# Cache pages gathered four at a time and transposed on TensorE

## The chip, the cores and the metric

The kernel runs on the 8 cores of one Trainium2 chip, four to a die. The time is that of one execution in device microseconds, from start to the end of the slowest core. Each core has five engines, each with its own instruction queue in program order: TensorE (PE; loads of its weights are shown apart, PEld), VectorE (DVE), ScalarE (ACT), GpSimd (POOL) and SyncE (SP). They wait for each other on semaphores only. Data come from HBM to SBUF by DMA; TensorE writes to PSUM, eight banks of 128 partitions x 512 fp32.

## The reference

One step of a hybrid decoder layer: retention (RetNet) and latent attention (MLA) side by side on the normed input, joined by sigmoid gates, then an MLP. There is one prompt of 16 + 512 tokens and 8 running sequences with one new token each and a past of 4096 tokens, held in a paged cache: 32 pages of 128 tokens for each sequence, found by `page_table`, with a latent vector `c` of 256 and a rotary key `kr` of 32 for each token. What the change touches is this loop, by sequence:

```python
def mla_keys(c, kr, w_uk, g_kn):
    k_nope = jnp.einsum('bsr,rhd->bshd', c, w_uk)
    k_rope = jnp.broadcast_to(kr[:, :, None, :], ...)
    return rms_norm(jnp.concatenate([k_nope, k_rope], axis=-1), g_kn)
...
    def step(carry, pidx):                      # one page
        m, l, acc = carry
        c = pool_c[pidx]
        kr = pool_kr[pidx]
        s = block_scores(c, kr)                 # q . mla_keys(c, kr) * scale
        m_new = jnp.maximum(m, s.max(axis=-1))
        alpha = jnp.exp(m - m_new)
        p = jnp.exp(s - m_new[..., None])
        acc = alpha[..., None] * acc + jnp.einsum('bhqk,bkr->bhqr', p, c)
        return (m_new, alpha * l + p.sum(axis=-1), acc), None
```

So a page is needed twice: transposed (features on the partitions) to make keys and scores, and as it is (tokens on the partitions) as values for `acc`. Everything is fp32.

## The kernel before

Each core works on a share of the prompt (64 tokens, with two rows for the new token of its own sequence 66 rows, called "own") and decodes that sequence with its 32 pages. No core waits for another.

**fp32 products.** An operand is split into a high part, rounded to the fp32r type, and the low rest; a product is three matmuls, high x high, high x low and low x high: L400, L401, L402 in `three` for the pages, L413, L414, L415 in `tile` for the streamed weights.

**The weight stream.** All large weights go through a ring of SBUF buffers in tiles of 128x2048 fp32 (1 MB): SyncE loads tile g (`fetch`), ScalarE makes the high part (`split_hi`, L171, called `S(g)`), VectorE the low part (`split_lo`, L176, called `L(g)`), TensorE multiplies and gives the buffer free (`ring.used`). A high part takes 1.9 us, a low part 2.3 us.

**The page stage.** Its order is one list, the same on TensorE, ScalarE and VectorE:

```python
    for n in range(8):
        WORK.append(("gate", n))
        for page in range(NPG * n // 8, NPG * (n + 1) // 8):
            WORK.append(("page", page))
            if page % GP == GP - 1:
                WORK.append(("turn", page // GP))
            if page % GP == 1 and page > GP:
                WORK.append(("rope", page // GP - 1))
```

A round is thus: a gate tile (12 matmuls with weights of the stream, own tokens), two pages, "rope" for the four pages before, two pages, "turn". For a page n, `page_t_hi` and `page_t_lo` (four buffers each, `CT_PARTS`) are made from the transposed page by ScalarE (copy, L794) and VectorE (subtraction, L1224), four pages ahead of use; TensorE multiplies them with the absorbed weights (24 matmuls, L400 to L402) into banks 0 to 3, two banks for a page (`pairs[n % 2]`); ScalarE squares the keys (L975, `k_squares`) and copies the unrotated scores (L794, `page_s_nope`), which frees the banks; VectorE sums the squares (L1270, `page_ssq`). "turn" (L637) transposes the rotary keys of four pages, 128x128, into bank 6, ScalarE copies them out (`page_krope_t`); "rope" (L623) multiplies them with the rotated query into bank 7, columns 0 to 31, and VectorE then computes `page_kr` (L1257), a factor (L1260), and adds the rope scores to the others (L1263, `page_s_raw`, signal `raw_done`). In VectorE's order, `page` with n % 4 == 1 is followed by the low part of the next weight, and "rope" comes behind that. On ScalarE the high part stands at the same place. The list `SOFT` follows: scores of the prompt, the last "rope", four more gates. Then come softmax, the values, the output projections and the MLP.

**The gathers.** GpSimd issues them as indirect DMAs (L1483), one page each, 64 in all: 32 from `ct`, which the host has laid out transposed (256 features and 32 rotary keys per row, 1.15 KB), into eight slots `page_t`; 32 from `c` (values, 1 KB rows) into five places, `page_values_x`, `_t`, `_d`, `_z` and `_y`. Eight transposed pages go out when the normed input is transposed (`y_done`), each further one when `page_t_lo` has freed its slot (`ct_lo_done`), with a value page between two of them. GpSimd also copies the rotary keys of four pages together (`kr_pages`, L1535, signal `krp`) and squares them (L1538).

**Ahead of the stage** stand `results(h)` and `new_state(h)` for the four heads of retention: the products of the value weights, and the update of the recurrent state in bank 7 (VectorE's L1213, `state_prev`). `new_state(3)` comes behind gate 0. Bank 6 holds a state product, banks 4 and 5 the results of the heads; the gates use banks 4 and 5 in turn.

## Time and profile before

| | |
|---|---|
| time, median of 3 runs | 441.44 us (436.06 to 447.74) |
| the profiled execution | 430.53 us |
| its span, slowest core (3) | 428.7 us |
| spans of all cores | 416.9 to 428.7 us |
| busy on core 3: PE / DVE / ACT / POOL | 88% / 70% / 53% / 31% |
| DMA on core 3 | 88.61 MB, of it 8.92 MB by GpSimd's gathers |
| last chain: PE / DVE / DMA / unknown / ACT | 58% / 15% / 8% / 6% / 5% |

A span runs from a core's first to its last instruction. The profile is that of one execution on the slowest of its cores; the trace holds all eight. "granted clock" is the share of TensorE's full speed that the throttle gave in a stretch. Idle time of an engine is put down to what ended it; "remote" stands for a releaser that the profile can't name, "issue" for time in which the engine waited for nothing that is shown. Core 3's page stage is the stretch from about 141 to 240 us.

### The profile page before, as it was taken

How to read it: one execution, taken by the hardware profiler on the slowest of the kernel's cores; microseconds unless marked ns; L12 is line 12 of the kernel's file. 1: busy time of each engine (PE TensorE's matmuls, PEld its weight loads, DVE VectorE, ACT ScalarE, POOL GpSimd, SP SyncE). 2: the span in 40 equal slices, each digit the busy share in tenths (PEclk: the TensorE clock that was granted, in tenths of full speed). 3: DMA queues.
4: the chain of work that ended last, by engine and by line, in shares of the span. 5: the costliest groups of instructions: out<-in, count | busy, mean ns of one | idle time of the engine just before them, and what ended most of it. 6: DMA issues, size and time to landing. Idle time of an engine off the chain costs nothing.

```text
span 428.7 us, 5492 instructions; the slowest of 8 cores (416.9 to 428.7 us)
## 1 busy us (share of the span) xinstructions
PE 378.0 (88%) x2072; PEld 272.2 (63%) x2072; DVE 300.7 (70%) x404; ACT 226.5 (53%) x326; POOL 132.4 (31%) x129
## 2 busy tenths in 40 slices
PE   0999876999997899653789999899998899999996
PEld 0999852488895888632678754446654556656653
DVE  3642999998354687630648786875597998888884
ACT  3658382462546675410556424340566777777771
POOL 0030689581185688886131141000000000000000
PEclk9999998999999699785699999999999999999999
DMA  7997255171059966533254125207599899999980
GB/s 207 341 361 270 70 200 196 18 297 50 16 192 308 305 191 213 202 99 109 102 163 129 81 99 196 98 2 294 152 319 326 312 319 328 346 344 338 342 308 25
DMA packets 15884, 88.61 MB, mean 207 GB/s; under 512 B 2908, under 2 KB 3054, under 8 KB 7666
## 3 DMA queue, kind: packets, MB, share of 16 engines
q1 hardware_dynamic: 12786, 79.35, 54.4%
q0 software_dynamic: 3072, 8.92, 7.1%
q8 instruction: 16, 0.26, 0.3%
q14 instruction: 10, 0.08, 0.1%
HBM read 87.30 MB, written 0.95 MB: 206 GB/s over the span
## 4 chain that ended last, share of the span: by engine, by line
PE 58%; DVE 15%; DMA 8%; another core or an unknown queue 6%; ACT 5%; issue 4%; SPq 2%; POOL 0%; ACTq 0%; DVEq 0%
PE pair L413 11%; PE pair L415 10%; PE pair L414 10%; DMA x_tok<-in_x_tok 5%; DVE ring_lo L176 5%; PE pair L400 3%; PE pair L402 3%; PE pair L401 3%; PE pair L679 3%; PE pair L711 2%; PE pair L533 2%; PE pair L650 2%; DMA ring_raw<-in_w_rg 2%; ACT ring_hi L171 2%
## 5 line engine op out<-in xcount | busy, mean ns | idle before, releaser
L176 DVE TENSOR_TENSOR ring_lo<-ring_raw,ring_hi 128x2048 fp32r<-128x2048 f32 (+2 forms) x68 | 152.3, 2248 | 43.4 <-ACT ring_hi L171 38.7
L171 ACT ACTIVATE ring_hi<-ring_raw 128x2048 fp32r<-128x2048 f32 (+2 forms) x68 | 126.3, 1857 | 62.4 <-PE pair L415 42.4
L400 PE MATMUL pair<-wq_hi,page_t_hi 128*128 128x260 f32 x128 | 40.9, 319 | 16.3 <-issue 8.4
L1483 POOL DMA_INDIRECT page_t<-in_ct,page_rows x32 | 34.7, 1085 | 28.9 <-PE pair L535 16.4
L1270 DVE TENSOR_REDUCE page_ssq<-k_squares 128x8 f32<-128x512 f32 x32 | 21.7, 681 | 29.2 <-ACT k_squares L975 21.2
L402 PE MATMUL pair<-wq_lo,page_t_hi 128*128 128x260 f32 x128 | 39.6, 310 | 1.1 <-issue 1.1
L975 ACT ACTIVATE k_squares<-pair 128x512 f32<-128x512 f32 x32 | 19.1, 597 | 40.3 <-remote 23.7
L401 PE MATMUL pair<-wq_hi,page_t_lo 128*128 128x260 f32 x128 | 39.5, 308 | 0.3 <-issue 0.3
L400 PEld LDWEIGHTS pair<-wq_hi,page_t_hi 128*128 128x128 f32 x128 | 27.6, 215 | 18.4 <-issue 17.7
L413 PE MATMUL pair<-ring_hi,own_x_hi 128*66 128x512 f32 (+1 forms) x64 | 26.5, 414 | 3.6 <-DVE ring_lo L176 2.4
L402 PEld LDWEIGHTS pair<-wq_lo,page_t_hi 128*128 128x128 f32 x128 | 27.6, 215 | 1.9 <-issue 1.9
L401 PEld LDWEIGHTS pair<-wq_hi,page_t_lo 128*128 128x128 f32 x128 | 27.7, 216 | 1.0 <-issue 0.6
L413 PE MATMUL pair<-ring_hi,h_t_hi 128*66 128x512 f32 x64 | 25.6, 400 | 2.1 <-DVE h_t_lo L1401 2.1
L1483 POOL DMA_INDIRECT page_values_y<-in_c,page_rows x21 | 24.8, 1180 | 5.7 <-issue 5.7
L413 PE MATMUL pair<-ring_hi,u_t_hi 128*66 128x512 f32 x64 | 25.3, 395 | 0.0
L415 PE MATMUL pair<-ring_lo,own_x_hi 128*66 128x512 f32 (+1 forms) x64 | 25.2, 394 | 0.0
L414 PE MATMUL pair<-ring_hi,own_x_lo 128*66 128x512 f32 (+1 forms) x64 | 25.2, 394 | 0.0
L415 PE MATMUL pair<-ring_lo,h_t_hi 128*66 128x512 f32 x64 | 25.2, 393 | 0.0
L415 PE MATMUL pair<-ring_lo,u_t_hi 128*66 128x512 f32 x64 | 25.1, 393 | 0.0
L414 PE MATMUL pair<-ring_hi,u_t_lo 128*66 128x512 f32 x64 | 25.1, 393 | 0.0
L414 PE MATMUL pair<-ring_hi,h_t_lo 128*66 128x512 f32 x64 | 25.1, 392 | 0.0
L427 PE MATMUL pair<-ring_hi,x_hi 128*128 128x288 f32 (+1 forms) x40 | 12.6, 315 | 10.9 <-DVE x_lo L1073 10.9
(328 smaller groups left out, 853.7 us busy)
## 6 DMA issues: line engine op xcount, KB each, us to landing
ring_raw<-in_w_up SPq DMA_DIRECT2D x16, 1024.0 KB, 8.8
ring_raw<-in_w_down SPq DMA_DIRECT2D x16, 1024.0 KB, 11.5
ring_raw<-in_w_rv SPq DMA_DIRECT2D x4, 1024.0 KB
ring_raw<-in_w_rg SPq DMA_DIRECT2D x4, 1024.0 KB
ring_raw<-in_w_gr SPq DMA_DIRECT2D x4, 1024.0 KB
ring_raw<-in_w_gm SPq DMA_DIRECT2D x4, 1024.0 KB
ring_raw<-in_w_ro SPq DMA_DIRECT2D x4, 1024.0 KB, 6.4
ring_raw<-in_w_out SPq DMA_DIRECT2D x4, 1024.0 KB, 10.7
```

The lines of the kernel that those rows point to most:

```text
L171: self.nc.scalar.activation(self.high[g % self.HI][:, 0:k * c], self.raw[self.slot[g]][:, 0:k * c], ACT.Copy).then_inc(self.hi_done, 1)
L176: self.nc.vector.tensor_tensor(self.low[self.slot[g]][:, 0:k * c], self.raw[self.slot[g]][:, 0:k * c], self.high[g % self.HI][:, 0:k * c]. ...
L400: mm(out, xh, wh, start=(n == 0), stop=False, skip_group_check=True)
L401: mm(out, xl, wh, start=False, stop=False, skip_group_check=True)
L402: last = mm(out, xh, wl, start=False, stop=(n == len(pairs_of) - 1), skip_group_check=True)
L413: mm(out, xh(k), wh[:, k, :], start=(first and k == 0), stop=False, skip_group_check=True)
L414: mm(out, xl(k), wh[:, k, :], start=False, stop=False, skip_group_check=True)
L415: end = mm(out, xh(k), wl[:, k, :], start=False, stop=(last and k == nk - 1), skip_group_check=True)
L679: done = mm(bank(7)[0:MH, 0:KVL], p_all[:, n, :], values, start=(n == 0), stop=(n == NPG), skip_group_check=True)
L975: nc.scalar.activation(k2[n % 2][:].rearrange("p (f h) d -> p f (h d)", f=2), pairs[n % 2][:, :, 0:HH * ND], ACT.Square).then_inc(k_sq, 1)
L1270: V.tensor_reduce(ssq[:, n, :], k2[n % 2][:], AX.X, ALU.add).then_inc(k_red, 1)
L1483: G_.indirect_dma_start(to, None, source, bass.IndirectOffsetOnAxis(ap=page_rows[:, n:n + 1], axis=0)).then_inc(signal, 16)
```

## The change

- **Layout on the host.** `ct` is gone. A row of `c` now holds four tokens of a page: 4 x 256 latents and 4 x 32 rotary keys, 4.6 KB. 32 rows are a page.
- **Gathers.** Eight, each of four pages, 128 rows of 4.6 KB (0.59 MB), into a place of its own: three in `page_group_x`, five in `page_group_y`. 4.7 MB in place of 8.9. Partition p of group g holds row p % 32 of page 4g + p // 32, so what the code calls page n (`page_values(n)`, column block n % 4 of a group) is one token in four of four pages; every token is still used once. GpSimd computes the row numbers with four multiplications in place of one. Group 0 goes out after the query's work, four at `y_done`, three when the last value weight is used; none waits for a slot.
- **Transposes.** `turn_page(n)` makes two transposes (L604 of the new kernel) of 128x128 into bank 6 (even n) or 5 (odd n). Page 0 is turned ahead of gate 0, pages 1 and 2 behind gate 0 and `new_state(3)`, page n + 3 behind the products of page n. It waits for the group (`cv_in`) and for `ct_lo_done` of page n - 2, which read the bank last. ScalarE and VectorE read the transposed page from PSUM. They run three pages ahead (`AHEAD`), not four; at the start only page 0 is split ahead of the weight `L(16)`, pages 1 and 2 behind gate 0 and `new_state(3)`.
- **Banks.** All gates use bank 4, and wait for the reader of the gate before. "turn" reads the rotary keys in the group directly, and writes to bank 7, columns 64 to 191 (HK is 64), beside the rope product; it waits for `raw_done` of n, for `sn_ready` and for the group. The copy `kr_pages` is gone.
- The line numbers behind L60 move: L400 to L402 become L402 to L404, L413 to L415 become L415 to L417, L171 stays, L176 becomes L177.

```diff
-CT_SLOTS = 2 * GP
+GROW = GP * (KVL + RD)
+AHEAD = 3
...
+    group = [cv_x[:, 2, :], cv_x[:, 0, :], cv_x[:, 1, :], cv_y[:, 3, :], cv_y[:, 4, :], cv_y[:, 0, :], cv_y[:, 1, :], cv_y[:, 2, :]]
+    AFTER_X, AFTER_Y = 1, 5
+    page_values = lambda n: group[n // GP][:, n % GP * KVL:(n % GP + 1) * KVL]
+    page_keys = lambda g: group[g][:, GP * KVL:GROW]
+    page_t = lambda n: bank(6 - n % 2)[:, 0:KVL]
...
+        def turn_page(n):
+            if n % GP == 0:
+                pe.wait_ge(cv_in[n // GP], 16)
+            if n == 0:
+                pe.wait_ge(st_out, 1)
+            if n == 1:
+                pe.wait_ge(o_out, RH)
+            wait(pe, ct_lo_done, n - 1)
+            for r in range(2):
+                last = turn(page_t(n)[:, r * P:(r + 1) * P], page_values(n)[:, r * P:(r + 1) * P], ident)
+            last.then_inc(ct_turned, 1)
+
+        turn_page(0)
...
-                if c < 2:
-                    pe.wait_ge(o_out, RH - 1 + c)
-                elif c < 4:
-                    pe.wait_ge(silu_done, c - 1)
+                if c == 0:
+                    pe.wait_ge(o_out, RH - 1)
+                elif c < 3:
+                    pe.wait_ge(silu_done, c)
                 else:
-                    pe.wait_ge(sig_done, c - 1)
-            tile(G["rg"] + n, bank(4 + c % 2)[0:OWN, :], *own(4 * half), half == 0, half == 1)
+                    pe.wait_ge(sig_done, c)
+            tile(G["rg"] + n, bank(4)[0:OWN, :], *own(4 * half), half == 0, half == 1)
...
             last.then_inc(k_done, 1)
+            if n + AHEAD < NPG:
+                turn_page(n + AHEAD)
...
                 if n == 0:
                     new_state(3)
+                    turn_page(1)
+                    turn_page(2)
...
             elif what == "turn":
-                pe.wait_ge(krp, n + 1)
+                pe.wait_ge(cv_in[n], 16)
+                pe.wait_ge(sn_ready, RH)
                 wait(pe, krp_out, n)
-                if n == 0:
-                    pe.wait_ge(st_out, 1)
-                turn(bank(6)[:, 0:P], kr_pages[:, n % 2, :], ident).then_inc(krp_turned, 1)
+                wait(pe, raw_done, n)
+                turn(bank(7)[:, HK:HK + P], page_keys(n), ident).then_inc(krp_turned, 1)
...
         def page_hi(n):
-            if n % 2 == 0:
-                act.wait_ge(ct_in[n % CT_SLOTS // 2], 32 * (n // CT_SLOTS + 1))
+            act.wait_ge(ct_turned, n + 1)
             wait(act, k_done, n + 1 - CT_PARTS)
-            copy(ct_hi[n % CT_PARTS][:], ct[:, n % CT_SLOTS, 0:KVL]).then_inc(ct_hi_done, 1)
+            copy(ct_hi[n % CT_PARTS][:], page_t(n)).then_inc(ct_hi_done, 1)
...
-        for n in range(CT_PARTS):
-            page_lo(n)
+        page_lo(0)
         L(16)
...
             if n == 0:
                 dve.wait_ge(ring.used, g + 1)
                 new_state(3)
+                page_lo(1)
+                page_lo(2)
...
-        for n in range(AFTER_X):
-            values(n)
+        pool.wait_ge(rows_set, GP + 1)
+        for g in range(AFTER_X):
+            gather(g)
         pool.wait_ge(y_done, KD)
-        for n in range(CT_SLOTS):
-            gather(ct[:, n, :], inputs["ct"], n, ct_in[n // 2])
...
+        for g in range(AFTER_X, AFTER_Y):
+            gather(g)
         pool.wait_ge(ring.used, G["rv"] + RH)
...
+        for g in range(AFTER_Y, NGR):
+            gather(g)
+        for g in range(NGR):
+            pool.wait_ge(cv_in[g], 16)
+            wait(pool, dn, 2 * (g - 2) + 1)
+            G_.tensor_tensor(kr_page_sq[:, g % 2], page_keys(g), page_keys(g), ALU.mult).then_inc(krp_sq, 1)
```

TensorE, end of page 7 and start of the next gate, before (`wq` are the absorbed weights, `own_x` the own tokens, `consts` holds the identity):

```order
L401 MATMUL pair<-wq_hi,page_t_lo_173 128x260
L402 MATMUL pair<-wq_lo,page_t_hi_169 128x260
L400 MATMUL pair<-wq_hi,page_t_hi_169 128x260
L401 MATMUL pair<-wq_hi,page_t_lo_173 128x260
L402 MATMUL pair<-wq_lo,page_t_hi_169 128x260
L637 MATMUL pair<-consts,kr_pages 128x128 [waits krp_out,krp]
L413 MATMUL pair<-ring_hi_130,own_x_hi 66x512 [waits ring_lo_done,o_out]
L414 MATMUL pair<-ring_hi_130,own_x_lo 66x512
```

The same place after the change:

```order
L402 MATMUL pair<-wq_hi,page_t_hi_167 128x260
L403 MATMUL pair<-wq_hi,page_t_lo_171 128x260
L404 MATMUL pair<-wq_lo,page_t_hi_167 128x260
L604 MATMUL pair<-consts,page_group_x 128x128 [waits ct_lo_done]
L604 MATMUL pair<-consts,page_group_x 128x128
L657 MATMUL pair<-consts,page_group_x 128x128 [waits krp_out,raw_done,sn_ready,cv_in1]
L415 MATMUL pair<-ring_hi_130,own_x_hi 66x512 [waits ring_lo_done,silu_done]
L416 MATMUL pair<-ring_hi_130,own_x_lo 66x512
L417 MATMUL pair<-ring_lo_116,own_x_hi 66x512
```

Between the last product of the page and the key transpose stand the two transposes of page 10, and the key transpose, which waited for GpSimd's copy `krp`, waits for `raw_done`, `sn_ready` and a gather.

VectorE, from the last value weight (`ring_lo_122`) to the first pages, before:

```order
L176 TENSOR_TENSOR ring_lo_122<-ring_raw_121,ring_hi_129 128x2048 [waits ring_hi_done]
L1213 SCALAR_TENSOR_TENSOR state_prev<-state_prev,consts,pair 128x256 [waits sn_done]
L1224 TENSOR_TENSOR page_t_lo_170<-page_t,page_t_hi_166 128x256 [waits ct_hi_done]
L1224 TENSOR_TENSOR page_t_lo_171<-page_t,page_t_hi_167 128x256 [waits ct_hi_done]
L1224 TENSOR_TENSOR page_t_lo_172<-page_t,page_t_hi_168 128x256 [waits ct_hi_done]
L1224 TENSOR_TENSOR page_t_lo_173<-page_t,page_t_hi_169 128x256 [waits ct_hi_done]
L176 TENSOR_TENSOR ring_lo_116<-ring_raw_115,ring_hi_130 128x2048 [waits ring_hi_done]
L1213 SCALAR_TENSOR_TENSOR state_prev<-state_prev,consts,pair 128x256 [waits sn_done,ring_used]
L1270 TENSOR_REDUCE page_ssq<-k_squares_158 128x8 [waits k_sq]
```

and after:

```order
L177 TENSOR_TENSOR ring_lo_122<-ring_raw_121,ring_hi_129 128x2048 [waits ring_hi_done]
L1234 SCALAR_TENSOR_TENSOR state_prev<-state_prev,consts,pair 128x256 [waits sn_done]
L1245 TENSOR_TENSOR page_t_lo_168<-pair,page_t_hi_164 128x256 [waits ct_hi_done]
L177 TENSOR_TENSOR ring_lo_116<-ring_raw_115,ring_hi_130 128x2048 [waits ring_hi_done]
L1234 SCALAR_TENSOR_TENSOR state_prev<-state_prev,consts,pair 128x256 [waits sn_done,ring_used]
L1245 TENSOR_TENSOR page_t_lo_169<-pair,page_t_hi_165 128x256 [waits ct_hi_done]
L1245 TENSOR_TENSOR page_t_lo_170<-pair,page_t_hi_166 128x256 [waits ct_hi_done]
L1292 TENSOR_REDUCE page_ssq<-k_squares_157 128x8 [waits k_sq]
L1245 TENSOR_TENSOR page_t_lo_171<-pair,page_t_hi_167 128x256 [waits ct_hi_done]
```

Of the four low parts ahead of weight 16 (`ring_lo_116`) one is left there; two follow behind the state update that waits for gate 0.

VectorE after the change, in a later round, from page 9 to page 10; this stretch is as it was, but for what the low part is made from:

```order
L1292 TENSOR_REDUCE page_ssq<-k_squares_158 128x8 [waits k_sq]
L1245 TENSOR_TENSOR page_t_lo_168<-pair,page_t_hi_164 128x256 [waits ct_hi_done]
L177 TENSOR_TENSOR ring_lo_120<-ring_raw_119,ring_hi_129 128x2048 [waits ring_hi_done]
L1279 TENSOR_REDUCE page_kr<-kr_page_squares 128x4 [waits krp_sq]
L1282 SCALAR_TENSOR_TENSOR page_t<-page_ssq,page_kr 128x32 [waits k_red,dn]
L1285 TENSOR_TENSOR page_s_raw<-page_s_nope,pair 128x32 [waits k_free,rope_done]
L1292 TENSOR_REDUCE page_ssq<-k_squares_157 128x8 [waits k_sq]
```

The read L1285, which gives `raw_done`, stands behind the low part of a weight, `ring_lo_120`.

## Rows read from the trace of the kernel before

**Rows 1.** The cores: span and mean granted TensorE clock.

```profile
core 2: 424.3 us, clock 0.972
core 3: 428.7 us, clock 0.956
```

**Rows 2.** TensorE's instructions that read page_t_hi, cores 2 and 3: ns min/median/max; first, last start.

```profile
L400 PE MATMUL pair<-wq_hi,page_t_hi x128: 277/282/457, 147.8 to 234.9; 128*128 128x260 f32 x128
L400 PE MATMUL pair<-wq_hi,page_t_hi x128: 278/282/780, 141.2 to 239.6; 128*128 128x260 f32 x128
```

**Rows 3.** Stretches of core 3: from:to, length, busy us per engine, clock, DMA share, GB/s.

```profile
100.00:118.00 18.00, 18.00 (x120) 15.60 (x119) 9.67 (x21) 7.74 (x13) 2.25 (x3) 1.00 0.05 18
118.00:140.00 22.00, 19.04 (x137) 16.42 (x135) 10.89 (x12) 12.10 (x27) 15.34 (x13) 1.00 0.77 254
181.00:210.00 29.00, 14.32 (x61) 11.83 (x61) 7.96 (x14) 6.44 (x18) 17.20 (x19) 0.62 0.34 105
```

**Rows 4.** Waits of ScalarE, 140 to 240 us, core 5, then core 3: us, times, longest.

```profile
ACT page_t_hi L794 <- DMA page_t<-in_ct,page_rows: 16.3, 6, 7.1
ACT k_squares L975 <- remote: 23.7, 4, 12.9
```

**Rows 5.** Timeline of GpSimd, core 3: start, duration, instruction, idle before and its releaser.

```profile
115.21 0.94 POOL L1483 DMA_INDIRECT page_t<-in_ct,page_rows  x1 [16.37 <-PE pair L535]
...
155.07 1.00 POOL L1483 DMA_INDIRECT page_t<-in_ct,page_rows  x1
156.34 1.23 POOL L1483 DMA_INDIRECT page_values_y<-in_c,page_rows  x1 [0.27 <-issue]
157.84 0.95 POOL L1483 DMA_INDIRECT page_t<-in_ct,page_rows  x1 [0.27 <-issue]
```

**Rows 6.** Timeline of TensorE, core 5, one undisturbed round of four pages.

```profile
151.80 0.27 PE L637 MATMUL pair<-consts,kr_pages 128*128 128x128 f32 x1
...
154.66 0.28 PE L400 MATMUL pair<-wq_hi,page_t_hi 128*128 128x260 f32 x1
...
160.64 0.27 PE L637 MATMUL pair<-consts,kr_pages 128*128 128x128 f32 x1
```

**Rows 7.** Timeline of TensorE, core 3: eight transposes in one row.

```profile
58.23 1.04 PE L464 MATMUL pair<-consts,c_tok 128*128 128x128 f32 x8
```

**Rows 8.** Timeline of ScalarE and VectorE, core 5, the same round.

```profile
157.73 0.60 ACT L975 ACTIVATE k_squares<-pair 128x512 f32<-128x512 f32 x1 [0.47 <-PE pair L402]
...
158.28 0.42 ACT L794 ACTIVATE page_t_hi<-page_t 128x256 fp32r<-128x256 f32 x1
158.59 1.92 ACT L171 ACTIVATE ring_hi<-ring_raw 128x2048 fp32r<-128x2048 f32 x1
160.54 2.29 DVE L176 TENSOR_TENSOR ring_lo<-ring_raw,ring_hi 128x2048 fp32r<-128x2048 f32 x1 [1.16 <-ACT ring_hi L171]
...
163.17 0.18 DVE L1263 TENSOR_TENSOR page_s_raw<-page_s_nope,pair 128x32 f32<-128x32 f32 x1
```

**Rows 9.** Timeline of TensorE: two idles ahead of page products, core 7, then core 4.

```profile
206.13 0.36 PE L400 MATMUL pair<-wq_hi,page_t_hi 128*128 128x260 f32 x1 [2.21 <-ACT page_s_nope L794]
209.04 0.36 PE L400 MATMUL pair<-wq_hi,page_t_hi 128*128 128x260 f32 x1 [2.10 <-ACT page_s_nope L794]
```

**Rows 10.** Stretches of core 7, core 4 and core 2, columns as in rows 3.

```profile
206.00:211.00 5.00, 4.87 (x21) 3.90 (x22) 3.81 (x7) 4.01 (x9) 4.50 (x5) 0.66 0.31 85
209.00:216.00 7.00, 6.96 (x47) 5.89 (x48) 5.81 (x11) 4.56 (x11) 5.85 (x7) 1.00 0.36 90
148.00:152.00 4.00, 4.00 (x23) 4.00 (x22) 2.96 (x5) 2.67 (x4) 3.39 (x3) 0.61 0.99 380
```

**Rows 11.** Timeline of the start: ScalarE of core 2, then VectorE of core 5.

```profile
147.78 1.92 ACT L171 ACTIVATE ring_hi<-ring_raw 128x2048 fp32r<-128x2048 f32 x1 [0.98 <-DMA ring_raw<-in_w_rg]
147.41 2.29 DVE L176 TENSOR_TENSOR ring_lo<-ring_raw,ring_hi 128x2048 fp32r<-128x2048 f32 x1 [1.37 <-ACT ring_hi L171]
149.61 0.47 DVE L1213 SCALAR_TENSOR_TENSOR state_prev<-state_prev,consts,pair 128x256 f32<-128x256 f32 x1
```

99 lines of the change are left out of this document (35 added, 64 removed).

## The prediction

> **What bounds the kernel now.** Read the list of the cores first [rows 1]. The cores don't talk to each other, so the slowest one sets the time: core 3 with a span of 428.7 us, core 2 next with 424.3. The profiled run took 430.53 us, 1.8 us more than that span. The median of the runs shown is 441.44 us, 2.5% above the profiled one; I make the sum against the profiled run and carry its ratio over to the median.
>
> Next the rows of the page products, TensorE's L400 [rows 2]: on core 2 they run from 147.8 to 234.9 us (87.1 us), on core 3 from 141.2 to 239.6 us (98.4). What follows the last of them takes the same on both: 424.3 - 234.9 = 189.4 and 428.7 - 239.6 = 189.1 us. So the time is the start of the pages, plus the page stage, plus 189; the change works on the first two.
>
> What holds the page stage? A table by stretches shows TensorE of core 3 busy for only 14.32 of 29 us from 181 to 210, at a mean granted clock of 0.62 [rows 3]. The waits of ScalarE name two things [rows 4]: on core 5 it waits 16.3 us for gathers of transposed pages, and on core 3 a further 23.7 us on something that the profile can't name. Behind the first stands GpSimd: a transposed page is issued at 155.07 and the next at 157.84, since a value page goes out between them, so one page takes 2.77 us of GpSimd [rows 5]. A page costs TensorE less than that.
>
> **The change, part by part.**
>
> *The floor of the stage.* One undisturbed round of four pages on core 5 goes from the key transpose at 151.80 to the next at 160.64: 8.84 us, of which the gate tile takes 2.86 (until 154.66) and four pages and a rope product 5.98, or 1.5 a page [rows 6]. From the first L400 to the last there are 7 rounds (61.9) and then three pages (4.4) and most of a last one (1.1): 67.4 us, against 87.1 on core 2.
>
> *Gathers.* 64 issues become 8 and GpSimd leaves the stage. The waits for gathers go. The first group can leave where the first value pages did, which were out when GpSimd fell idle at 98.8; the next four at 115.2 [rows 5]; the last three wait for the last value weight's buffer, at about 134. Group 5 is first read at page 20, over 40 us into the stage, so nothing is left to wait for.
>
> *Transposes.* Two per page. Eight transposes of 128x128 took 1.04 us, the last running out for 0.27, so one comes each 0.11 us and a pair costs 0.22 [rows 7]. Pairs 3 to 31 lie in the stage: 29 x 0.22 = 6.4. Pairs 1 and 2 stand before page 0: 0.4.
>
> *ScalarE and VectorE* read each transposed page from PSUM in place of SBUF, in the same count. The pair for page n+3 is made after page n, two pages ahead of need; I cost them at nothing. If that cover went, it would be one copy and one subtraction a page (0.42 for the copy [rows 8], about as much for the other).
>
> *The new wait.* The key transpose "turn" moves into bank 7, where the rope product lies, and now waits for raw_done: VectorE must have read the previous rope product. That read (L1263) stands in VectorE's order behind a weight split. On core 5 the squares of the second page of a round start at 157.73, ScalarE's split at 158.59, VectorE's at 160.54, and the read runs from 163.17 to 163.35 [rows 8]. It is tied to those squares by fixed work (0.86 + 1.95 + 2.63). The key transpose stood at 160.64 [rows 6]; three pairs push it to 161.30. It must now wait until about 163.4: **2.1 us**, with the next gate and pages queued behind it on TensorE, and ScalarE and VectorE behind those. Rounds 1 to 6 pay this in the stage (12.6). In round 7 only page 28 still makes a pair and page 29 has no copy (0.31) ahead of its split: 163.1 - 160.6 = 2.5, ahead of the prompt scores. Waits together: 15.1 us. Of 87.1 - 67.4 = 19.7 us that could be won, transposes and this wait take back 21.5.
>
> *The clock.* What does an idle of 2.1 us do? The old trace has two like it in front of page products [rows 9]: after 2.21 us (core 7, until 206.13) the granted clock of the 5 us that follow is 0.66; after 2.10 us (core 4, until 209.04) it is 1.00 for 7 us [rows 10]. What a fall costs is the share of its stretch that the granted clock leaves out [rows 10]: core 7's 5 us at 0.66 give 1.7 us, core 2's 4 us from 148 at 0.61 give 1.6, both a mixture of 1.2 and 2.4 GHz. The start of the pages on core 2 is such a stretch already, and its 1.6 us are not yet in the sum. With seven new idles and that one I take a fall at half of the eight, 4 x 1.7 = 6.8 us; the bounds are 1.7 and 13.6.
>
> The Trainium skill speaks against this change here: by "TensorE: Matmul & The Clock Gate", Part 4: PE-mode transpose, transposes don't count as TensorE being busy. Each new wait has a pair in front and a key transpose behind, so by that rule the idle would be about 2.5 us and the clock would fall each time, and the sum would be rival 1's 442.4 where the rows give 435.6; no row shows it, since the transposes of the old trace stand beside real work.
>
> *The start.* VectorE now does the low part of page 0 alone ahead of the weight split, and those of pages 1 and 2 behind it and a state update. Core 2 starts that weight's high part at 147.78, as its load lands [rows 11]; the low part follows 1.95 behind [rows 8], the update 2.20 behind that (core 5, 147.41 and 149.61), the update takes 0.47 and page 1's low part about 0.4, as the copy: 5.0 us. So page 1 of core 2 can start at 152.8; page 0 would be over at about 149.9 to 150.4: 2.4 to 2.9 us of waiting. Against that, four groups (2.4 MB) leave at 115 us, when the DMA engines of core 3 are busy to a share of 0.05 [rows 3, 5], and the load of 118 to 140 us (0.77) loses the gathers it had; the last three groups (1.8 MB) leave at about 134 us, in its midst. I bound the shift of the weights by 3 us each way and take 2 us earlier: net +0.5.
>
> **The sum**, for core 2, the latest starter: 147.8 + 0.4 + 0.5 + 67.4 + 6.4 + 12.6 + 2.5 + 6.8 + 189.4 = 433.8 us of span, 435.6 with the 1.8. That is 1.2% over 430.53; on the median, **446 us**.
>
> **The rivals.** (1) *The clock falls at every wait.* Each new idle has a pair of transposes ahead and a key transpose behind, neither of which takes TensorE long, and 2.21 us were followed by a fall; against it, 2.10 weren't [rows 9, 10]. All eight fall. It adds 6.8 us: 442.4, 2.8% over, 454 us. It decides from about seven of eight falls, or from five if the weights come late by 3 us. This is the way that the Trainium skill's page "TensorE: Matmul & The Clock Gate", Part 4: PE-mode transpose, would have it.
> (2) *Faster: the unnamed waits go with the gathers.* The runs shown lie 11 us over the profiled one, and core 3 has 23.7 us of waits without a name. If these come from the 64 gathers, runs and profile would meet near the sum, 435.6 us; from two falls of the clock or fewer (3.4 us less) that is 432 or below, over 2% faster, and 429 with one. Against it: core 3's waits are put down to nothing, and core 5, with as many gathers, has none [rows 4].
> (3) *The new wait isn't felt*, because VectorE runs ahead. Then 15.1 us and the clock falls (5.1) go: 415.4, 426 us. Against it: the 5.44 us from squares to read are busy work and hand-overs, with no slack.
> (4) *The gathers don't come sooner*: eight large ones could land late. The first group has some 40 us until its transposes, ahead of page 0, and the second, read first at page 4, over 10 us into the stage, leaves at 115 [rows 5]; the load of 118 to 140 us is 0.77 of the link [rows 3], so that even at the 0.23 left, 0.59 MB take a fraction of that. It gives 441 us or more.
>
> **How the numbers follow.** The wait taking the gain's place with the clock falling about half the time 50% (446, its own range 437 to 450); rival 1, or late weights, 34% (454); rival 2 11%; rivals 3 and 4 together 5%. About 2% is what a measurement of this kernel can tell from no change (below 432.6, above 450.3). Faster takes most of rival 2 and rival 3: 0.15; slower is rival 1 with a little of the first less a little of its own: 0.35; within it 0.50. The range leaves out the floor of rival 3 and the far end of rival 1 with late weights: 431 to 459.
>
> **What would show it.** GpSimd: 8 issues, none behind 145 us. ScalarE: no wait for a gather. TensorE: each key transpose from the second on idle for about 2 us ahead of it, released by VectorE's read of the rope product; rounds of about 11.8 us at full clock (8.84 + 4 x 0.22 + 2.1) and 13.5 with a fall; 64 more transposes at 0.11. PEclk: dips behind key transposes. The stage from first L400 to last: 88 to 100 us on every core, tail 192. It is wrong if rounds take 9.7 us, if the idle is under 1 us, or if the pages start more than 3 us from 148 us on core 2.

## The result and the profile after

| | before | after the change |
|---|---|---|
| median of 10 runs each | 435.94 us | 446.03 us |
| lowest to highest | 431.98 to 457.24 | 443.51 to 453.36 |
| ratio | | 1.0266 (95% interval 1.0212 to 1.032) |
| the profiled execution, span of its slowest core | 428.7 us (core 3) | 440.8 us (core 2) |

The changed kernel is 2.7% slower. Some executions of either kernel run a few per cent longer, with the cores of one die at a lower clock; the medians count them and the ratios leave them out.

That the forecast said 446 us as well is luck. It was a ratio of 1.01 on a median of 441.44 us, and ten runs put the kernel before at 435.94; on that the forecast ratio would have given 441 us. A base 5 us too high and a cost 5 us too low cancelled each other. In the profiled execution, where the sum was made, the gap is 440.8 - 433.8 = 7.0 us of span. I had given the most (0.50) to a time within 2%, and it is slower by more than that (0.35).

The head of the page of the profile after, with its parts on busy time and on DMA queues, and below it the clock row of the page before:

```profile
span 440.8 us, 5574 instructions; the slowest of 8 cores (429.0 to 440.8 us)
...
PE 391.3 (89%) x2136; PEld 278.7 (63%) x2136; DVE 302.9 (69%) x404; ACT 226.8 (51%) x326; POOL 63.2 (14%) x68
...
PEclk9999988699999999888988769999999999999999
...
q0 software_dynamic: 1152, 4.72, 3.2%
```

```profile
PEclk9999998999999699785699999999999999999999
```

GpSimd's gathers moved 4.72 MB in place of 8.92. A digit of the clock row stands for 11 us. The last dips of before, up to the 21st digit, lie in the page stage; after, the 23rd and 24th (242 to 264 us, 7 and 6) lie behind it, where the row before has 9.

Next the three stretches of the sum on core 2. The page products (L402 of the new kernel, L400 before), their first and last start, on core 2 and on core 4:

```profile
L402 PE MATMUL pair<-wq_hi,page_t_hi x128: 278/282/420, 146.9 to 243.0; 128*128 128x260 f32 x128
L402 PE MATMUL pair<-wq_hi,page_t_hi x128: 277/282/371, 143.6 to 232.2; 128*128 128x260 f32 x128
```

Beside [rows 2]: core 2 starts at 146.9 us (147.8 before). Its stage takes 96.1 us (87.1 before), core 4's takes 88.6. What follows the last of them takes 440.8 - 243.0 = 197.8 us on core 2, and 430.3 - 232.2 = 198.1 on core 4, where it was 189.4.

What TensorE waits for on core 2 from 130 to 250 us (waits: us, times, longest):

```profile
PE pair L657 <- DVE page_s_raw L1285: 14.5, 7, 2.4
```

These are the key transposes, released by VectorE's read of the rope product. Each of them in the timeline of TensorE (start, duration, instruction, idle before and its releaser), on core 2 and below it on core 4:

```profile
166.65 0.30 PE L657 MATMUL pair<-consts,page_group_x 128*128 128x128 f32 x1 [2.00 <-DVE page_s_raw L1285]
...
178.68 0.30 PE L657 MATMUL pair<-consts,page_group_x 128*128 128x128 f32 x1 [2.02 <-DVE page_s_raw L1285]
...
192.16 0.30 PE L657 MATMUL pair<-consts,page_group_y 128*128 128x128 f32 x1 [2.00 <-DVE page_s_raw L1285]
...
205.69 0.30 PE L657 MATMUL pair<-consts,page_group_y 128*128 128x128 f32 x1 [2.02 <-DVE page_s_raw L1285]
...
219.20 0.30 PE L657 MATMUL pair<-consts,page_group_y 128*128 128x128 f32 x1 [2.01 <-DVE page_s_raw L1285]
...
232.73 0.30 PE L657 MATMUL pair<-consts,page_group_y 128*128 128x128 f32 x1 [2.02 <-DVE page_s_raw L1285]
...
245.96 0.30 PE L657 MATMUL pair<-consts,page_group_y 128*128 128x128 f32 x1 [2.41 <-DVE page_s_raw L1285]
```

```profile
163.57 0.30 PE L657 MATMUL pair<-consts,page_group_x 128*128 128x128 f32 x1 [2.00 <-DVE page_s_raw L1285]
...
175.62 0.31 PE L657 MATMUL pair<-consts,page_group_x 128*128 128x128 f32 x1 [2.02 <-DVE page_s_raw L1285]
...
187.57 0.30 PE L657 MATMUL pair<-consts,page_group_y 128*128 128x128 f32 x1 [2.02 <-DVE page_s_raw L1285]
...
223.43 0.30 PE L657 MATMUL pair<-consts,page_group_y 128*128 128x128 f32 x1 [2.00 <-DVE page_s_raw L1285]
...
235.09 0.30 PE L657 MATMUL pair<-consts,page_group_y 128*128 128x128 f32 x1 [2.41 <-DVE page_s_raw L1285]
```

The idle is 2.00 to 2.02 us in six rounds and 2.41 in the last, on both cores. But core 4's rounds are 11.95 to 12.05 us long, and of core 2's rounds shown only one is (166.65 to 178.68); its other four in the stage are 13.5, and the stretch from 232.73 to the last transpose is 13.2 where core 4's is 11.7. These five, 1.5 to 1.6 us each and 7.8 together, are the clock. The table by stretches has it too (columns as in [rows 3]): core 4 and core 3 through the stage, then core 2 and core 4 behind it.

```profile
160.00:232.00 72.00, 59.93 (x430) 52.08 (x429) 43.44 (x87) 36.48 (x88) 2.39 (x6) 1.00 0.28 96
160.00:232.00 72.00, 59.96 (x366) 48.48 (x367) 40.75 (x84) 30.88 (x76) 2.39 (x6) 0.88 0.24 81
243.00:262.00 19.00, 16.59 (x43) 9.19 (x42) 12.09 (x27) 1.46 (x5) 2.75 (x4) 0.64 0.00 1
233.00:250.00 17.00, 14.91 (x34) 8.16 (x35) 11.21 (x27) 0.66 (x3) 2.73 (x4) 0.61 0.01 1
```

Core 4 keeps 1.00 through the stage with all its idles, core 3 has 0.88. Behind the last key transpose both core 2 and core 4 stand at 0.61 to 0.64 for 17 to 19 us, that is at 1.2 GHz for most of it.

Why the idle is there shows in VectorE and ScalarE of core 4, in the round that ends with the transpose at 175.62, to be read beside [rows 8]:

```profile
169.88 0.60 ACT L996 ACTIVATE k_squares<-pair 128x512 f32<-128x512 f32 x1 [0.67 <-PE pair L404]
...
170.69 1.93 ACT L172 ACTIVATE ring_hi<-ring_raw 128x2048 fp32r<-128x2048 f32 x1
172.66 2.29 DVE L177 TENSOR_TENSOR ring_lo<-ring_raw,ring_hi 128x2048 fp32r<-128x2048 f32 x1 [1.12 <-ACT ring_hi L172]
...
175.29 0.18 DVE L1285 TENSOR_TENSOR page_s_raw<-page_s_nope,pair 128x32 f32<-128x32 f32 x1
```

From the squares at 169.88 to the read at 175.29 it takes 5.41 us (5.44 before): a chain of the high split, the low split and three small operations, the read the last of them. TensorE is through with its pages 3.7 us after those squares (175.62 less the idle of 2.02).

GpSimd issues its last gather on core 2 at 146.63 and takes no further part in the stage but to square keys. ScalarE of the same core starts the high part of weight 16 at 144.48, 3.3 us earlier than before [rows 11]:

```profile
146.63 2.90 POOL L1507 DMA_INDIRECT page_group_y<-in_c,page_rows  x1 [0.30 <-issue]
144.48 1.92 ACT L172 ACTIVATE ring_hi<-ring_raw 128x2048 fp32r<-128x2048 f32 x1
```

### The profile page after: what moved, and what is told of

It is laid out like the page before. It is cut to its first block, busy times and chain, and to the rows that moved or that the text cites. A ratio compares the mean times of both kernels' runs of the same rounds, so it can differ in the third digit from the quotient of the medians.

```text
span 440.8 us, 5574 instructions; the slowest of 8 cores (429.0 to 440.8 us)
## 1 busy us (share of the span) xinstructions
PE 391.3 (89%) x2136; PEld 278.7 (63%) x2136; DVE 302.9 (69%) x404; ACT 226.8 (51%) x326; POOL 63.2 (14%) x68
## 3 DMA queue, kind: packets, MB, share of 16 engines
q0 software_dynamic: 1152, 4.72, 3.2%
## 4 chain that ended last, share of the span: by engine, by line
PE 59%; DVE 14%; DMA 10%; issue 7%; ACT 7%; SPq 2%; POOL 0%; ACTq 0%; DVEq 0%
PE pair L415 10%; PE pair L417 10%; PE pair L416 10%; DMA x_tok<-in_x_tok 6%; ACT ring_hi L172 4%; DVE ring_lo L177 3%; DMA ring_raw<-in_w_down 3%; PE pair L699 2%; PE pair L670 2%; PE pair L489 2%; PE pair L731 2%; PE pair L402 2%; PE pair L404 2%; PE pair L403 2%; PE pair L535 2%
## 5 line engine op out<-in xcount | busy, mean ns | idle before, releaser
L177 DVE TENSOR_TENSOR ring_lo<-ring_raw,ring_hi 128x2048 fp32r<-128x2048 f32 (+2 forms) x68 | 151.9, 2244 | 47.3 <-ACT ring_hi L172 47.2
L402 PE MATMUL pair<-wq_hi,page_t_hi 128*128 128x260 f32 x128 | 38.5, 301 | 0.0
L403 PE MATMUL pair<-wq_hi,page_t_lo 128*128 128x260 f32 x128 | 36.5, 285 | 0.0
L404 PE MATMUL pair<-wq_lo,page_t_hi 128*128 128x260 f32 x128 | 36.3, 284 | 0.0
L415 PE MATMUL pair<-ring_hi,own_x_hi 128*66 128x512 f32 (+1 forms) x64 | 29.5, 461 | 4.9 <-DVE ret_keys_sin L1141 3.1
L417 PE MATMUL pair<-ring_lo,own_x_hi 128*66 128x512 f32 (+1 forms) x64 | 29.2, 456 | 0.0
L416 PE MATMUL pair<-ring_hi,own_x_lo 128*66 128x512 f32 (+1 forms) x64 | 29.0, 453 | 0.0
L415 PE MATMUL pair<-ring_hi,h_t_hi 128*66 128x512 f32 x64 | 25.6, 399 | 2.1 <-DVE h_t_lo L1423 2.1
L402 PEld LDWEIGHTS pair<-wq_hi,page_t_hi 128*128 128x128 f32 x128 | 24.9, 195 | 1.2 <-issue 1.0
L415 PE MATMUL pair<-ring_hi,u_t_hi 128*66 128x512 f32 x64 | 25.2, 394 | 0.2 <-DVE u_t_lo L1450 0.2
L417 PE MATMUL pair<-ring_lo,h_t_hi 128*66 128x512 f32 x64 | 25.1, 393 | 0.0
L417 PE MATMUL pair<-ring_lo,u_t_hi 128*66 128x512 f32 x64 | 25.1, 393 | 0.0
L403 PEld LDWEIGHTS pair<-wq_hi,page_t_lo 128*128 128x128 f32 x128 | 24.6, 192 | 0.5
L404 PEld LDWEIGHTS pair<-wq_lo,page_t_hi 128*128 128x128 f32 x128 | 24.4, 191 | 0.0
L429 PE MATMUL pair<-ring_hi,x_hi 128*128 128x288 f32 (+1 forms) x40 | 12.8, 319 | 11.8 <-DVE x_lo L1094 11.8
L415 PEld LDWEIGHTS pair<-ring_hi,own_x_hi 128*66 128x66 f32 x64 | 10.3, 160 | 12.7 <-issue 6.8
L447 PE MATMUL pair<-x_lo,ring_hi 128*128 128x266 f32 (+1 forms) x64 | 18.3, 286 | 0.0
```

Of the source, the lines that this page charges most:

```text
L177: self.nc.vector.tensor_tensor(self.low[self.slot[g]][:, 0:k * c], self.raw[self.slot[g]][:, 0:k * c], self.high[g % self.HI][:, 0:k * c]. ...
L402: mm(out, xh, wh, start=(n == 0), stop=False, skip_group_check=True)
L403: mm(out, xl, wh, start=False, stop=False, skip_group_check=True)
L404: last = mm(out, xh, wl, start=False, stop=(n == len(pairs_of) - 1), skip_group_check=True)
L415: mm(out, xh(k), wh[:, k, :], start=(first and k == 0), stop=False, skip_group_check=True)
L416: mm(out, xl(k), wh[:, k, :], start=False, stop=False, skip_group_check=True)
```

## The experiments

In all kernels "wait" is the idle ahead of a key transpose, "stage" the time from the first to the last page product, and "tail" what follows the last of them to the end of the core's span. The ratio is to the kernel before measured beside it on the same chip, with the 95% interval. Not all sections were measured on the same chip, so medians of different sections can be some us apart for no reason of the kernel's; the stages and tails of the traces don't have this weakness.

### Taking the wait away: all rounds

VectorE's order is changed; nothing else.

```diff
                 if n % GP == 1:
+                    if n > GP:
+                        rope(n // GP - 1)
                     L(G["rg"] + n // GP + 3)
-            elif what == "rope":
+            elif what == "rope" and False:
                 rope(n)
```

> The changed kernel, with VectorE's three operations of "rope" put ahead of the low part of the weight in every round instead of behind it; nothing else moves. Theory (the wait for raw_done is what the change costs): VectorE's read then comes about 2.2 us after the squares of the round's second page, the key transpose some 3.6 us after them, so the seven idles of 2.01 us (six) and 2.40 us (one), 14.5 us in all, go, and with them the stretches at a low granted clock behind them: on core 2 five of six in the stage (8.5 us) and the 13.7 us at half speed after the last (6.8 us). Core 2's span from 440.8 to about 411, the slowest core about 412, time about 414, 5% under the kernel before. Rival (the weight's low part, now 0.6 us later, or ScalarE, holds TensorE next): the idle moves to the gate tile, and at most a few us are won. Rival (the clock falls for another reason than these idles): 14.5 us go and the low stretches stay: about 426 us of span.

Measured: 418.23 us, ratio 0.970 (0.938 to 1.002). The timeline of VectorE and of TensorE on core 2, a round of it:

```profile
161.97 0.69 DVE L1292 TENSOR_REDUCE page_ssq<-k_squares 128x8 f32<-128x512 f32 x1 [0.64 <-ACT k_squares L996]
...
163.33 0.18 DVE L1285 TENSOR_TENSOR page_s_raw<-page_s_nope,pair 128x32 f32<-128x32 f32 x1
164.12 2.29 DVE L177 TENSOR_TENSOR ring_lo<-ring_raw,ring_hi 128x2048 fp32r<-128x2048 f32 x1 [0.61 <-ACT ring_hi L172]
155.17 0.27 PE L657 MATMUL pair<-consts,page_group_x 128*128 128x128 f32 x1
...
164.89 0.27 PE L657 MATMUL pair<-consts,page_group_x 128*128 128x128 f32 x1
```

Its page products, and below them the table by stretches, in the stage and behind it:

```profile
L402 PE MATMUL pair<-wq_hi,page_t_hi x128: 277/282/371, 146.7 to 222.2; 128*128 128x260 f32 x128
```

```profile
160.00:220.00 60.00, 60.00 (x442) 53.56 (x442) 44.84 (x90) 36.56 (x91) 2.41 (x6) 1.00 0.37 126
222.00:241.00 19.00, 19.00 (x79) 11.31 (x78) 14.66 (x27) 5.40 (x9) 6.08 (x6) 1.00 0.21 65
```

The read now comes at 163.33, ahead of the weight's low part at 164.12, and the key transposes have no idle in their rows. They stand 9.72 us apart. The stage takes 75.5 us, the tail 412.0 - 222.2 = 189.8, the clock is 1.00 in both stretches. The interval reaches past 1. So the changed kernel, this one and one that follows below were measured again side by side on one chip.

> The changed kernel unchanged, on the same chip as the two that follow, so that the step between them is read within one chip. Expected: ratio to the kernel before 1.02 to 1.03, the seven idles and the low clock behind the last as in its first trace.

> The changed kernel with VectorE's "rope" ahead of the weight's low part. Its first measurement gave a ratio of 0.97 with an interval that reached from 0.938 to 1.002. Theory: no idle ahead of a key transpose and no low clock in the stage or behind it, so 25 to 28 us (6%) under the changed kernel and a ratio of 0.955 to 0.97 to the kernel before. Rival (the first measurement was a lucky one): within 10 us of the changed kernel.

Measured: the changed kernel 443.94 us (ratio 1.033, 1.019 to 1.046), the one with the earlier read 414.40 us (0.964, 0.952 to 0.976). One move in one engine's order is worth 29.5 us, 6.6%, and turns the change from a loss into a gain. The two readings of that kernel differ by 4 us. In this second trace of the changed kernel the seven waits are as in the first, 14.4 to 14.5 us a core, but the stage takes 94.8 to 98.2 us on all cores where it took 88.6 to 96.7: how often the clock falls behind them differs between executions (20 falls behind 48 such waits in the first trace, all cores taken together, 41 behind 48 in this one).

### The last wait alone, and the other six alone

The same edit, with the condition `n // GP == 7` in the one, `0 < n // GP < 7` in the other; the rounds left out read at the old place.

> The changed kernel, with VectorE's "rope" ahead of the low part of the weight in the last round alone. Theory: only the last wait goes, 2.4 us, and with it the low clock from there through the prompt scores (13.7 to 17.1 us at half speed on all eight cores of the changed kernel's trace, 6.8 to 8.5 us): 9 to 11 us less than the changed kernel, about level with the kernel before (ratio 0.995 to 1.01). What follows the last page product takes 189 to 190 us as before the change, not 198 to 201. Rival (the low clock behind the stage comes from the sparse work of the prompt scores itself): 2.4 us less, ratio 1.02.

> The changed kernel, with VectorE's "rope" ahead of the low part of the weight in rounds 1 to 6, and the last as it is. Theory: six idles of 2.01 us go (12.1 us) and the falls of the clock behind them (none on core 4, five on core 2, 1.7 us each): the stage from first to last page product takes about 76 us on every core (88.6 to 96.7 in the changed kernel); the last wait of 2.4 us and the low clock behind it stay, the rest takes 198 to 201 us. Time 12 to 20 us under the changed kernel, ratio to the kernel before about 0.975. Rival (another wait takes the place of these): the stage stays over 85 us.

Measured: 437.96 us (1.013, 0.997 to 1.030) with the last wait gone, 425.11 us (0.983, 0.958 to 1.008) with the other six gone. Page products and table by stretches on core 2, first with the last wait gone:

```profile
L402 PE MATMUL pair<-wq_hi,page_t_hi x128: 277/282/420, 143.2 to 237.8; 128*128 128x260 f32 x128
```

```profile
238.00:257.00 19.00, 19.00 (x77) 11.19 (x76) 14.44 (x27) 5.38 (x8) 6.07 (x6) 1.00 0.19 66
```

Then with the six others gone; the timeline row between the two is that of the last key transpose:

```profile
L402 PE MATMUL pair<-wq_hi,page_t_hi x128: 277/282/368, 147.1 to 221.2; 128*128 128x260 f32 x128
```

```profile
224.11 0.30 PE L657 MATMUL pair<-consts,page_group_y 128*128 128x128 f32 x1 [2.40 <-DVE page_s_raw L1285]
```

```profile
150.00:221.00 71.00, 71.00 (x524) 63.48 (x523) 51.88 (x101) 45.47 (x106) 2.41 (x6) 1.00 0.44 146
224.00:243.00 19.00, 18.89 (x43) 10.30 (x43) 9.27 (x23) 0.97 (x2) 2.75 (x4) 0.55 0.00 1
```

Without the last wait the tail is 426.9 - 237.8 = 189.1 us, at a clock of 1.00. With it, and no other, the stage is 74.1 us (the sum had 67.4 + 6.4 = 73.8), and the tail 422.1 - 221.2 = 200.9 us, at 0.55. The other cores agree: tails of 188.9 to 190.8 us on all eight without the last wait, of 199.9 to 201.1 on all eight with it alone. So the last wait of 2.4 us costs some 11 us here. The medians, of different chips and with intervals that overlap for the last wait, say 8 us for it (446.03 less 437.96) and 21 for the other six (446.03 less 425.11). Together that is 29, and both together gave 28 to 29.5.

The prompt's scores, which stand behind the last wait, are not sparse, as two of the expectations call them: TensorE is busy for 18.89 of the 19 us, at 0.55. Without the idle in front it runs the same work at 1.00 (238:257 above). Nor does the idle's length of 2.4 us by itself make the low clock last. The trace of before has an idle of 2.79 us ahead of the key transpose at 198.44 on core 5, within the stage, and the clock of the 19 us behind it is 0.91:

```profile
198.00:217.00 19.00, 18.10 (x114) 14.91 (x114) 10.98 (x23) 8.39 (x22) 15.56 (x17) 0.91 0.54 184
```

Which trait of the scores keeps the clock low, once it has fallen, no run here tells.

### The last wait put into the kernel before

```diff
+                if n == NGR - 1:
+                    wait(pe, raw_done, n)
                 turn(bank(6)[:, 0:P], kr_pages[:, n % 2, :], ident).then_inc(krp_turned, 1)
```

> The kernel before, with one wait more: the key transpose of the last round waits for raw_done, as in the changed kernel; in the other rounds it doesn't. Theory: one idle of 2 to 2.5 us ahead of it, and 10 us or more of low clock behind it on most cores: what follows the last page product takes 196 to 201 us in place of 189, and the kernel is 7 to 11 us slower than before (ratio 1.016 to 1.026). Rival (the low clock behind the stage needs the transposes or the gaps of the earlier rounds): 2.4 us slower at most, ratio under 1.01.

Measured: a median of 445.93 us where the kernel before had 435.62 beside it. The five runs spread from 437.58 to 454.45 and no interval is given, so the time doesn't price the wait. The trace does, since four cores keep their clock behind the wait and four don't. Cores 4 to 7 have the longer spans in it (428.0 to 444.1 us), so I read the other die: three of its cores keep the clock, core 1 doesn't. The timeline rows of the last key transpose, on core 0 and on core 1:

```profile
229.07 0.30 PE L639 MATMUL pair<-consts,kr_pages 128*128 128x128 f32 x1 [2.39 <-DVE page_s_raw L1265]
233.74 0.30 PE L639 MATMUL pair<-consts,kr_pages 128*128 128x128 f32 x1 [2.40 <-DVE page_s_raw L1265]
```

The page products of the two cores, then the 19 us behind:

```profile
L400 PE MATMUL pair<-wq_hi,page_t_hi x128: 277/282/555, 140.7 to 226.2; 128*128 128x260 f32 x128
L400 PE MATMUL pair<-wq_hi,page_t_hi x128: 278/282/557, 147.2 to 230.8; 128*128 128x260 f32 x128
```

```profile
228.00:247.00 19.00, 17.93 (x71) 10.42 (x71) 13.18 (x30) 3.78 (x4) 4.11 (x6) 1.00 0.20 62
232.00:251.00 19.00, 17.26 (x37) 9.35 (x38) 10.85 (x27) 0.32 (x2) 2.75 (x4) 0.55 0.00 0
```

The wait is the same, 2.39 and 2.40 us. Core 0 has a tail of 417.3 - 226.2 = 191.1 us at full clock, core 1 one of 431.0 - 230.8 = 200.2 at 0.55. So the idle costs 2 us over the 189 of before, and the fall, where it comes, 9 us more; the other cores fall in one or the other group, at 191.4 to 193.4 and at 199.2 to 200.0. "Most cores" had been expected to fall; it was half. In the changed kernel all eight do, and why only half do here stays open. The fall needs no transposes of pages in front of it, and, as the kernel with the six others gone showed, no waits in earlier rounds either.

### The last wait left in, but filled

Ahead of the last key transpose TensorE computes something that nobody reads: 18 products of a page in the one kernel, 20 transposes in the other. The wait for `raw_done` stays.

```diff
+                if n == NGR - 1:
+                    for i in range(18):
+                        mm(bank(5)[:, 0:WQN], ct_hi[3][:, 0:P], wq_hi[:, 0, :], start=True, stop=True)
                 wait(pe, raw_done, n)
```

```diff
+                if n == NGR - 1:
+                    for i in range(20):
+                        turn(bank(5)[:, 0:P], page_values(NPG - 1)[:, 0:P], ident)
                 wait(pe, raw_done, n)
```

> The changed kernel, with 18 products of the page kind (128x128 by 128x260, each about 0.12 us) into a free bank just ahead of the last key transpose, results unused; the wait for raw_done stays. They fill 2.2 of the 2.4 us of the last idle. Theory (the low clock through the prompt scores follows from that idle): no fall behind the stage, what follows the last page product takes 192 us in place of 198 to 201, the kernel is about 8 us faster than the changed one (ratio to the kernel before about 1.01). Rival (the clock falls for another reason, the sparse prompt scores): low stretch and time stay as they are.

> The same place filled with 20 transposes of 128x128 (each about 0.11 us) in place of products, results unused. If transposes keep TensorE's clock up as products do, it is as fast as the kernel filled with products (192 us behind the last page product). If they don't count as work for the clock, the low stretch of 13.7 to 17.1 us behind the stage stays, and what follows the last page product takes 198 to 201 us as in the changed kernel. I hold the second for likelier, 60 to 40.

Measured: 438.55 us (1.010, 0.996 to 1.025) with products, 439.21 us (1.013, 1.003 to 1.024) with transposes. The timeline of the fill and of the key transpose behind it, then the stretch that follows, on core 3; with products:

```profile
240.06 2.32 PE L658 MATMUL pair<-wq_hi,page_t_hi 128*128 128x260 f32 x18
242.55 0.33 PE L660 MATMUL pair<-consts,page_group_y 128*128 128x128 f32 x1 [0.17 <-DVE page_s_raw L1288]
```

```profile
240.00:259.00 19.00, 18.84 (x85) 11.85 (x85) 14.75 (x30) 3.15 (x7) 4.11 (x6) 1.00 0.14 56
```

And with transposes:

```profile
243.33 2.35 PE L658 MATMUL pair<-consts,page_group_y 128*128 128x128 f32 x20
245.81 0.33 PE L660 MATMUL pair<-consts,page_group_y 128*128 128x128 f32 x1
```

```profile
244.00:263.00 19.00, 18.86 (x84) 11.50 (x82) 14.00 (x30) 3.21 (x6) 4.11 (x6) 1.00 0.16 56
```

Both keep the clock at 1.00, and the tails are 191.0 to 194.2 us on all sixteen cores where the changed kernel has 198 to 201. So useless work shortens the tail by some 7 us, which prices the fall apart from the idle, whose time is spent all the same. The ratios say 1.3 to 1.6% under the changed kernel's 1.027, but the changed kernel wasn't measured beside these two and the intervals overlap. I had held it for likelier that transposes wouldn't help; they do.

### The price of the transposes

The kernel with the earlier read, and each page transposed twice.

```diff
-            for r in range(2):
+            for r in (0, 1, 0, 1):
                 last = turn(page_t(n)[:, r * P:(r + 1) * P], page_values(n)[:, r * P:(r + 1) * P], ident)
```

> The kernel with VectorE's "rope" ahead of the weight's low part, and each page transposed twice into the same place (four transposes in place of two). It prices the transposes. Theory (a pair costs TensorE 0.22 us, and nothing else is late): the stage takes 29 x 0.22 = 6.4 us more, 81.5 in place of 73.8 to 75.5, and the kernel 6 to 7 us more. Rival (ScalarE, VectorE or their hand-overs set the pace): the stage grows by under 3 us. Rival (transposes lower the clock): falls appear in the stage that had none.

Measured: 424.06 us (0.971, 0.955 to 0.988), 5.8 us over the first measurement of the kernel without the doubling and 9.7 over its second. Core 0's page products:

```profile
L402 PE MATMUL pair<-wq_hi,page_t_hi x128: 279/282/368, 144.8 to 225.8; 128*128 128x260 f32 x128
```

The stage takes 81.0 us there and 80.1 to 81.0 on all cores, where it took 73.8 to 75.5: 29 more pairs for 6 us, 0.2 us each. Its key transposes are 10.6 us apart in place of 9.72, four pairs of 0.22. No core's clock falls in it. The medians can differ by more than the stage: the slowest core of this trace, core 6, starts its pages as late as 150.2 us.

### The start

The kernel with the earlier read; page 1 is transposed ahead of gate 0 on TensorE, its high and low parts made ahead of weight 16.

```diff
         turn_page(0)
+        turn_page(1)
...
-                    turn_page(1)
                     turn_page(2)
```

```diff
         page_lo(0)
+        page_lo(1)
         L(16)
```

> The kernel with VectorE's "rope" ahead of the weight's low part, and page 1 transposed and split ahead of gate 0 and of weight 16, as page 0 is; page 2 stays behind. The wait of 0.7 to 1.5 us behind page 0 for page 1's low part goes, the stage takes 74 us in place of 75 on all cores; the start may come up to 0.4 us later for the second subtraction ahead of the weight. Net 0.5 to 1 us of about 418, not to be told from none by the times alone, so the stage and the wait are what to read. Rival (the wait moves to the next page): no change.

> The same, with page 1 transposed and split ahead of gate 0. Theory: 1.1 us of wait less, 0.2 to 0.3% under the kernel without it, ratio 0.95 to 0.967; the 4 us by which it came out lower in two different calls are chips and runs, not the edit. Rival (the start is worth more than its wait): the 4 us stand here too.

Measured: 413.87 us (0.953, 0.943 to 0.964), and in the second measurement 414.67 us (0.964, 0.947 to 0.981) beside 414.40 without the edit. Core 2 of the first:

```profile
L402 PE MATMUL pair<-wq_hi,page_t_hi x128: 278/282/368, 145.9 to 219.7; 128*128 128x260 f32 x128
```

The stage is 73.8 us, the sum's floor with its transposes to the tenth. The wait behind page 0 is gone, and the time doesn't show it.

### The control: the earlier read in the kernel before

The first edit, made to the kernel before.

> The kernel before, with VectorE's "rope" ahead of the low part of the weight in every round and nothing else. It is the control for the order itself: there the key transpose doesn't wait for raw_done. Theory (the earlier read gains only because the changed kernel's key transpose waits for it): the same time as the kernel before, ratio 0.99 to 1.01; the stage, which GpSimd's issues pace, stays at 84 to 98 us and what follows at 189 us. Rival (the earlier read helps the page stage by itself): the stage gets some us shorter and the ratio falls under 0.985.

Measured: 433.87 us beside 435.80, ratio 1.004 (0.997 to 1.011), no difference. Core 2's page products, as in [rows 2]:

```profile
L400 PE MATMUL pair<-wq_hi,page_t_hi x128: 277/282/557, 148.2 to 235.6; 128*128 128x260 f32 x128
```

Its stage takes 87.4 us (87.1 before), and 82.5 to 94.5 over the eight cores (85.0 to 98.4 before). The read's place matters only where the key transpose waits for it.

Not tried: a place for the transposed keys that shares no bank with the rope product. Banks 0 to 3 hold the products of two pages, 4 the gate, 5 and 6 the transposed pages, 7 the rope product; none is free, and another bank would bring a wait for its own readers.

## Why the prediction came out as it did

Term by term for core 2, in us:

| term | as predicted | as the runs have it |
|---|---|---|
| start of the pages | 147.8 + 0.4 + 0.5 = 148.7 | 146.9 |
| floor and transposes of the stage | 67.4 + 6.4 = 73.8 | 73.8 |
| wait behind page 0 | in the 0.5 above | 0.9 |
| six waits | 12.6 | 6 x 2.2 = 13.4 |
| last wait | 2.5 | 2.4 |
| clock in the stage | 6.8 for it and the next row (four falls of eight) | 5 x 1.56 = 7.8 |
| clock behind the stage | in the 6.8 | 6.0 (197.8 - 189.4 - 2.4) |
| rest | 189.4 | 189.4 |
| sum | 433.8 | 440.6 of 440.8 |

The clock took 13.8 us where 6.8 were set, and that is the whole of the 7.0 us that were missing: an earlier start and slightly longer waits all but cancel.

- **What bounds the stage and its floor.** Right. With the waits gone the key transposes are 9.72 us apart, 8.84 + 4 x 0.22, and the stage takes 73.8 us. GpSimd is out of it. Doubled transposes measured 0.2 us a pair.
- **The new wait.** Right in place, number and cause: seven, released by the read, 2.01 us in six rounds (2.1 predicted) and 2.41 in the last (2.5). Rounds of 12.0 us at full clock and 13.5 with a fall came as forecast (11.8 and 13.5). A round loses a little more than its row says: 11.95 us on core 4 against 9.72 without the wait, so 2.2 each. Since undoing it in one engine's order gave back 29.5 us, no other cause is left for the loss.
- **The clock: the step that failed.** It had each fall at 1.7 us, "a fall at half of the eight, 4 x 1.7 = 6.8 us". In the stage the price (1.56 us) was fair, and so was the share over all cores of this trace (20 of 48); but the slowest core sets the time, and core 2 fell five times in six, core 4 never, at idles of the same 2.01 us. But above all the last wait isn't one of eight alike. What stands behind it are the prompt's scores, and there the clock stays low for most of 17 to 19 us, on all eight cores: 6.0 us on core 2 for a fall set at 1.7 with an even chance, and a tail of 197.8 us where 192 was forecast. With the six other waits gone, that one idle left tails of about 200 us in place of 189; with the idle filled they were 191 to 194. The old trace had no idle of this kind there, and I took the price from stretches of page products that stood elsewhere. I should have bounded it by the length of the next stretch that doesn't look like them, not by 1.7.
- **Rival 1**, the clock falling at every wait, gave 442.4 us for the profiled run; that size was nearly met (442.6), its mechanism only in part: core 2 skipped one of its six waits in the stage and had no fall at the start, and one long fall made up for them. The Trainium skill's rule behind it ("TensorE: Matmul & The Clock Gate", Part 4: PE-mode transpose), that transposes don't count as busy, isn't borne out here: 20 fp32 transposes in the last idle kept the clock at 1.00, as 18 products did. That an idle of 2.5 us would then bring a fall each time was my own inference from that rule; behind the six shorter waits a fall came in 20 of 48 cases of this trace.
- **Rival 2**, the unnamed waits go with the gathers. They did go: ScalarE of core 3, 23.7 us of them before [rows 4], has none in the changed trace, nor does any core of it wait for a gather in the stage. It didn't bring the time under the sum, since that needed two falls of the clock or fewer. What these waits were stays open.
- **Rival 3** would have been the outcome with the earlier read: its price was 415.4 us for the profiled run (426 on the median that was too high), and with nothing waiting the profiled runs took 415.9 and 413.5, the medians 418.2 and 414.4. Its condition, a VectorE that runs ahead, is just what didn't hold.
- **Rival 4**, late gathers, didn't come: no engine of any core waits for a group between 130 and 250 us.
- **The start.** The wait behind page 0 is 0.9 us on core 2, where I had 2.4 to 2.9, and at most 1.7 in any trace. The load there was used 3.3 us earlier (2 predicted, 3 the bound), so weight 16 was out of VectorE's way sooner. GpSimd's last group left core 2 at 146.63, where I had said that none would be behind 145; nothing waited for it.

## What to carry to other kernels

When a product moves into a PSUM bank that already has a reader, look where that reader's operation stands in its own engine's order: here three operations of 0.6 us stood behind a weight split of 2.3 us, and the waiting for them cost 29.5 us, more than the rest of the change wins (3.6%, some 16 us). Moved ahead, the same change is a gain of 3.6% (0.952 to 0.976) in place of a loss of 2.7% (3.3% in the measurement beside it). And an idle of TensorE is priced by what follows it too: 2.0 us ahead of a gate tile and page products cost 2.2 to 3.8 us, 2.4 us ahead of the prompt's scores cost 2 to 4 on the cores that kept their clock and 8 to 12 on the others.

## What the runs showed of the hardware that was not expected

- After the same idle of 2.4 us, in the same kernel, four cores kept the full clock and four ran 19 us at a mean of 0.55, 9 us of difference in the end (three and one on the die read above). In the changed kernel and its variants that leave this idle as it is, all cores of each trace fell.
- Low clock isn't a sign of an engine with little to do: in the two rows of 0.55 shown above TensorE was busy for 17.3 and 18.9 of 19 us.
- At idles of 2.00 to 2.02 us in the page stage one core never fell and another fell five times in six. Once a core's rounds were 13.5 us long they mostly stayed so.
- Useless work can be worth its place: 2.3 us of unread products, or of unread transposes, in an idle that must be waited out, took the tail from 198 to 201 us to 191 to 194.
- A gather of 128 rows of 4.6 KB took GpSimd no longer to issue than one of 1.15 KB: 0.93 to 0.94 us at the least in both kernels, with single ones of up to 2.9 us.
- TensorE loses 0.2 us at each idle beyond the idle itself: 11.95 us a round with a row of 2.01 us, 9.72 without.
